# One barrier instead of two at the ends of fifteen stages, and semaphores cleared by GpSimd in runs behind it

## The diff under test

At the stage's end only the Block's own barrier is left. Behind it POOL clears the stage's semaphores, with one instruction for each run of consecutive numbers, and goes on into its list for the next stage; the other four engines do not wait for that. A semaphore's number is given back to the allocator one stage later, so that no stage uses a number that is still being cleared. One semaphore of `phase_sample` gets another name, since its old one is still held by the stage ahead.

```diff
--- before.py
+++ after.py
@@ -222,7 +222,7 @@
 
     def __init__(self, nc, ctx, io):
         self.nc, self.ctx, self.io = nc, ctx, io
-        self.sems = []
+        self.sems, self.cleared = [], []
 
     def sem(self, name):
 
@@ -231,12 +231,16 @@
 
     def end_phase(self):
 
-        for sem in self.sems:
-            self.nc.gpsimd.sem_clear(sem)
-        self.nc.all_engine_barrier()
-        for sem in self.sems:
+        for sem in self.cleared:
             self.nc.release_semaphore(sem)
-        self.sems = []
+        at = sorted(sem.num for sem in self.sems)
+        starts = [n for n in at if n - 1 not in at]
+        for start in starts:
+            stop = start
+            while stop in at:
+                stop += 1
+            self.nc.gpsimd.sem_clear(range(start, stop))
+        self.sems, self.cleared = [], self.sems
 
     def sb(self, ctx, name, shape, dt=F32):
         return ctx.enter_context(self.nc.sbuf_tensor(name, shape, dt))
@@ -2871,7 +2875,7 @@
         k_turned, kt_ok, scored, topped = g.sem("d_k_turned"), g.sem("d_kt_ok"), g.sem("d_scored"), g.sem("d_topped")
         exped, corr_ok, pturned, pt_ok = g.sem("d_exped"), g.sem("d_corr_ok"), g.sem("d_pturned"), g.sem("d_pt_ok")
         valued, new_valued, acc_ok = g.sem("d_valued"), g.sem("d_new_valued"), g.sem("d_acc_ok")
-        ew_ok, summed, swap_ok, chain = g.sem("d_ew_ok"), g.sem("d_summed"), g.sem("d_swap_ok"), g.sem("d_chain")
+        ew_ok, summed, swap_ok, chain = g.sem("d_ew_ok"), g.sem("d_totalled"), g.sem("d_swap_ok"), g.sem("d_chain")
         pair_ok, on_ok, ot_ok, out_ok = g.sem("d_pair_ok"), g.sem("d_on_ok"), g.sem("d_ot_ok"), g.sem("d_out_ok")
         w_ok, wo_ok, w_high, w_low = g.sem("fx_w_ok"), g.sem("fx_wo_ok"), g.sem("fx_high"), g.sem("fx_low")
         gate_done, gated = g.sem("fx_gate_done"), g.sem("fx_gated")
```

## The computation

```python
h = layer_norm(ALPHA * x + 0.5 * swiglu(x, w_ffn_gate[0], w_ffn_up[0], w_ffn_down[0]), ln_g[0], ln_b[0])
proj = h @ w_in
rq, rk, rv, rg, fq, fk, fv, fl, mq, gl = jnp.split(proj, SPLIT_IDX, axis=-1)
ro, ret_state = retention(rotary(rq), rotary(rk) * DK_R ** -0.5, rv, ret_s0)
ret_out = (silu(rg) * head_norm(ro, ret_gn_g)) @ w_ret_o
logf = log_sigmoid(fl + b_forget)
fox_out = fox_attention(fq, cumsum(logf), offset, k_all, v_all, ...) @ w_fox_o   # forgetting attention
mem_out = (softmax(mq @ mem_k.T * DM ** -0.5) @ mem_v) @ w_mem_o                 # 256 memory tokens
g = sigmoid(gl + b_gate)
mix = (g[0] * ret_out + g[1] * fox_out + g[2] * mem_out) @ w_out
h = layer_norm(ALPHA * h + mix, ln_g[1], ln_b[1])
y = layer_norm(ALPHA * h + 0.5 * swiglu(h, w_ffn_gate[1], w_ffn_up[1], w_ffn_down[1]), ln_g[2], ln_b[2])
```

## The kernel as it stood

| stage | function | Block line | semaphores |
|---|---|---|---|
| 1 | phase_load_memory | L426 | 26 |
| 2 | phase_up, layer 0 | L728 | 14 |
| 3 | phase_down, layer 0 | L990 | 8 |
| 4 | phase_norm_in | L1398 | 16 |
| 5 | phase_retention | L1580 | 22 |
| 6 | phase_attention_in | L1840 | 22 |
| 7 | phase_cross_prompt | L2052 | 10 |
| 8 | phase_cross_sample | L2206 | 19 |
| 9 | phase_fox_prompt | L2377 | 17 |
| 10 | phase_mix_bias | L2623 | 20 |
| 11 | phase_sample | L2892 | 43 |
| 12 | phase_out_norm | L3354 | 16 |
| 13 | phase_up, layer 1 | L728 | 17 |
| 14 | phase_down, layer 1 | L990 | 8 |
| 15 | phase_final | L1132 | 15 |

### One profiled run, no edit

The page is one execution under the profiler, slowest core; times in us unless marked ns, Lnnn a source line. Parts: engine busy times, 40 slices in busy tenths (PEclk is TensorE's granted clock), DMA queues, the critical chain, the costliest instruction groups (busy, mean ns, idle before and its releaser), DMA issues. The chain is left out here.

```text
span 3400.7 us, 60108 instructions
## 1 busy us (share of the span) xinstructions
PE 3116.0 (92%) x22058; PEld 2824.1 (83%) x22058; DVE 1240.9 (36%) x2305; ACT 975.8 (29%) x1945; POOL 928.3 (27%) x825
## 2 busy tenths in 40 slices
PE   7999998997898998688999999999895999998997
PEld 6999998996896998556888766666695999998997
DVE  6433333324307332554111122223345433333335
ACT  5333332001101111354100144444335333332002
POOL 0444442333220221022111112112072444442331
PEclk8999999998898999999999999999897999999998
DMA  6222224211112212311111399999542222214212
GB/s 224 77 76 76 76 83 146 96 57 37 28 28 61 56 38 66 100 50 42 38 50 47 109 303 306 300 303 299 194 118 96 77 76 76 76 63 172 96 58 80
DMA packets 312588, 369.95 MB, mean 109 GB/s; under 512 B 24608, under 2 KB 209388, under 8 KB 311156
## 3 DMA queue, kind: packets, MB, share of 16 engines
q1 hardware_dynamic: 301012, 352.12, 32.0%
q0 software_dynamic: 11424, 15.76, 1.7%
HBM read 321.58 MB, written 46.20 MB: 108 GB/s over the span
## 5 line engine op out<-in xcount | busy, mean ns | idle before, releaser
L801 PE MATMUL u_b<-xc_hi_f,u_w_hi 128*128 128x272 f32 x2464 | 717.7, 291 | 35.4 <-DVE br L900 15.1
L801 PE MATMUL u_b<-xc_hi_f,u_w_lo 128*128 128x272 f32 x2464 | 715.8, 290 | 0.0
L801 PE MATMUL u_b<-xc_lo_f,u_w_hi 128*128 128x272 f32 x2464 | 712.1, 289 | 0.0
L801 PEld LDWEIGHTS u_b<-xc_hi_f,u_w_hi 128*128 128x128 f32 x2464 | 466.6, 189 | 36.9 <-issue 36.9
L801 PEld LDWEIGHTS u_b<-xc_lo_f,u_w_hi 128*128 128x128 f32 x2464 | 467.4, 190 | 0.0
L801 PEld LDWEIGHTS u_b<-xc_hi_f,u_w_lo 128*128 128x128 f32 x2464 | 466.3, 189 | 0.0
L770 POOL TENSOR_TENSOR u_w_lo<-br,u_w_hi 128x512 fp32r<-128x512 f32 x231 | 298.4, 1316 | 336.4 <-ACT u_w_hi L822 336.4
L900 DVE TENSOR_TENSOR br<-br,u_b 128x272 f32<-128x272 f32 x440 | 184.5, 436 | 552.2 <-PE u_b L801 545.3
L834 ACT COPY br<-u_b 128x272 f32<-128x272 f32 x352 | 126.5, 386 | 424.4 <-PE u_b L801 423.2
L1082 DVE SCALAR_TENSOR_TENSOR br<-f_acc,br 128x1092 f32 x80 | 103.6, 1295 | 323.7 <-PE f_acc L214 323.7
L2983 PEld LDWEIGHTS d_ktp<-ident_sb,br 128*128 128x128 f32 x1024 | 116.0, 143 | 77.5 <-DMA br<-cache_fox_k 36.0
(11 more groups left out here) (444 smaller groups left out, 6324.0 us busy)
## 6 DMA issues: line engine op xcount, KB each, us to landing
br<-cache_fox_k SPq DMA_DIRECT2D x256, 256.0 KB, 5.8
br<-cache_fox_v SPq DMA_DIRECT2D x256, 256.0 KB, 6.6
hid_d<-br SPq DMA_DIRECT2D x44, 544.0 KB, 3.2
mem<-w_ffn_down SPq DMA_DIRECT2D x80, 256.0 KB, 2.9
mem<-w_out SPq DMA_DIRECT2D x24, 512.0 KB, 4.1
mem<-w_ffn_gate SPq DMA_DIRECT2D x11, 1024.0 KB, 5.7
br<-w_ffn_up SPq DMA_DIRECT2D x11, 1024.0 KB, 5.4
br<-w_ffn_gate SPq DMA_DIRECT2D x11, 1024.0 KB, 5.6
```

What stands on the lines that cost most here:

```text
L801: mm = nc.tensor.matmul(dst, wt[:, q, k, :], src[:, q, k, :], start=(k == 0 and x == 0 and q not in (3, 6)), stop=(k == H - 1 and x == 2), ...
```

## Measured

Faster: a run takes 0.59% less time than it did.

The changed kernel takes 3385.09 us in the median of four runs (3380.68 to 3391.6), the kernel before beside it 3404.13 (3402.26 to 3407.15). The ratio is 0.9941, with a 95% interval of 0.9928 to 0.9955: 0.6% faster. The prediction, 3380.7 with a range of 3374 to 3388, was right in its sign, and its range holds the median. Its ratio, 3380.7 / 3402.44 = 0.9936, lies in the interval. The profiled execution went from a span of 3400.7 us to 3382.3, 18.4 less, where 21.8 were forecast.

The account below looks back on a forecast made before the run. The prediction took one long chain of PE work, busy 92% of the span, as the bound. Terms -21.95 + 0.06 + 0.13 = -21.8 us took 3402.4 to 3380.7 us, range 3374 to 3388.

Parts of the forecast that it names:

- The fifteen stretches: At stage ends, all engines idle between the Block's release and the second barrier's; removing that barrier gives -21.95 us.
- The full stretches: Four stretches with DMA engines full: PE's first product might wait for earlier transfers, losing at most 5.7 us; nothing taken.
- The clears on POOL: 17 clears in runs behind the release delay POOL alone: +0.06 us at stage 4, +0.13 at the program's end.
- the low end: For POOL's clears: a run costs as much as one single clear, 0.064 us; taken as +0.06 at stage 4.
- The clock: At stage starts, shorter idle before PE could lose up to 10.4 us or win some at half speed; nothing taken.
- rival 1: At stage starts, low-clock stretches end where they did: up to 10.4 us lost, 3391, mostly near 3386; chance 0.09.
- rival 3: At stages 4, 11 and 15 the shorter pause avoids the clock drop: some 3 us at each of two, 3375; chance 0.06.
- Rival 2: At fifteen stage ends, instruction fetches the second barrier had covered come into the open: 16 us, 3397; chance 0.03.
- Rival 4: PE's loop in `phase_up`, shifted in its code blocks, no longer stays in the engine: 66 us, 3446; chance 0.02.
- Rival 5: At stage ends, the Block's barrier needs the second or something waits for the clears: time stays 3402; chance 0.02.

Follow-up runs that it names:

- experiment 1: The changed kernel with the second barrier put back behind the 17 clears, so only clearing in runs is left: 3391.98 us, ratio 0.9959.
- experiment 2: The changed kernel with its clears one by one again, 273 on POOL behind the single barrier: 3390.6 us, ratio 0.9957.
- experiment 3: The changed kernel with its 17 clears in runs issued by SP instead of POOL: 3381.14 us, ratio 0.9930.
- experiment 5: The changed kernel once more with nothing edited, measured again beside the kernel before: 3384.52 us, ratio 0.9931.

## Review

### Why the prediction was right, step by step

- **The fifteen stretches, -21.95 us: right in full.** No row of the second barrier is left, and PE's starts stand behind the one release as they stood behind the second. The split into clears and barrier was right as well: 15.7 and 6.2 us in experiment 1, the 6.2 with the runs' own time in them, against 17.5 and 4 predicted.
- **The full stretches lose nothing: right.** Stages 2, 3, 13 and 14 start PE 0.12, 3.70, 4.47 and 3.70 us behind the release, as before. No first product came to wait for a transfer issued earlier.
- **The clears on POOL, +0.06 us at stage 4 and +0.13 at the end: right in kind, undersized.** One step that failed is the low end, "a run costs as much as one". A run costs 6 ns a number above some 20, so 0.10 at stage 4 and 0.2 at the end. Another is the reading that PE's first product waits for POOL's first work at stage 4 only. The list of PE's waits before has stage 7 too, where PE waits for POOL's copy to `c_q`:

```profile
PE c_sc L2075 <- POOL c_q L2067: 6.1, 1, 6.1
```

With clears in runs that cost next to nothing, 1.17 us from release to PE's start instead of 1.15; behind 22 single clears it is 2.34. At stages 3 and 14 POOL now ends PE's wait, at the same moment, 3.70 us behind the release, and behind single clears (8, 14, 17 and 22 of them) it is late at four starts (experiment 2).
- **The clock, 0: the term that was mis-sized in the profiled execution**, whose stages are 3.3 us longer in sum. PE is busy 4.1 us longer in them and idle 0.8 shorter, so the clock covers the growth as a whole, though not stage by stage: in stage 11, waits for transfers grew as well. In four executions whose stages hold the same lists (the two of the changed kernel, experiments 1 and 3) the stages sum to 3382.0, 3379.7, 3381.5 and 3378.9 us, 0.2 to 3.3 above the one profile of before. So "nothing" is at the end of what was met and not in its middle, which is 1.8. But that one profile of before is a quick one, and beside experiment 5 the change was worth more than the sum, so how much of this growth is the change's is not shown. At stages 3 and 14 the traces look like rival 1: the low stretch did not move along with the start. PE worked 5.2 to 6.2 us at 0.50 before it ended in the three traces with one barrier and clears in runs (the first profile after, experiments 3 and 5), and 3.5 and 2.9 us before. Yet it was 4.7 and 4.2 in experiment 1, with a second barrier at each end, and 3.4 and 3.5 in experiment 2, with one barrier and PE's start 1.6 us later behind the release. That the sooner start is the cause is therefore argued, and stays open. At stage 4 it is rival 3's: a shorter low stretch after a shorter pause. The two work against each other, and neither alone is the result.
- **Rival 2, fetches in the open: not seen.** PE's starts would show it, by 1.1 us at each end. The Trainium skill (Runtime: NRT & Kernel Launch, Instruction fetch mechanics), by whose rule a branch to a page that isn't held waits for it, is not contradicted by that: no start here shows such a fetch, with the second barrier or without.
- **Rival 4, the loop: not seen.** Between 150 and 505 us the one queue that moved anything is still the data's, as in the earlier trace rows:

```profile
q1 hardware_dynamic: 22848, 27.89, 24.2%
```

- **Rival 5, nothing happens: fell** with the ratio.

### What to carry over

A barrier between stages that one engine's housekeeping fills costs every engine the whole of that housekeeping; read it between the two releases, where all engines show nothing, and ask first whether the housekeeping can be done in fewer instructions (here 15.7 of 22 us), then who must wait for it. Behind a barrier, housekeeping is as dear as the first result of the engine that does it, so give it to the engine whose first result is wanted last (here that is argued: with the runs on SP the kernel's time could not be told apart, experiment 3). Where a pause before PE gets shorter, look at where the low clock ends and not only where it begins, and in more than one execution of each kernel. Filling the pause with products was worth as much at one stage (stage 15, 5.9 to 7.3 us) as the second barrier at all fifteen (6.2).

### What the runs showed of the hardware

- Clearing a run of semaphores on POOL takes longer with its length: 68 ns for 8, 135 for 20, 267 for 43, one for a single number 38. On SP the same 17 took 36 to 95 ns.
- POOL and DVE exclude each other in the splits at stage 3: POOL's 512 columns take 1.27 us when POOL is first and 2.38 when DVE begins 0.04 us ahead of it. A delay of 0.13 us changed who is first. The Trainium skill (SBUF — State Buffer, SBUF: two separate sides) says that a DVE instruction with two inputs from that memory and a POOL instruction that reads it share a pair of ports, which the one that starts first holds to its end. The trace agrees: POOL's instruction is 1.11 us longer behind one of DVE that takes 1.29 us, and when POOL is first it is DVE's that grows, to 2.33 us.
- A low stretch of the clock can end at the same moment though PE's work starts 1.9 us sooner (548.0 at stage 3), and end sooner with it elsewhere (4.7 instead of 6.3 us behind the start of stage 4). With the same lists on PE it can also end elsewhere from one execution to the next: 13.0, 9.8 and 10.0 us behind the release of stage 10 in the first profile after and experiments 3 and 5.
